# Splitting the adaLN modulation matmuls between the prologue and the first HGRN loop

## The chip, the cores and the metric

The kernel runs on all 8 cores of one Trainium2 chip. Each core works on one prompt of 2048 tokens and on 16 of the 128 decode sequences (8 tokens each), with its own copy of the weights in HBM. The metric is the device time in microseconds (us) of the slowest core.

## What is computed

One decoder layer. A conditioning vector per sequence gives, through one matmul, six modulation vectors: shift, scale and gate for the mixer (sh1, sc1, g1) and for the FFN (sh2, sc2, g2). The first two are needed by the first norm, the other four not before the mixer's output is added.

```
def decoder_layer(x, c, s0, ...):
    mod = (silu(c) @ w_ada + b_ada)[:, None, :]          # w_ada: 1024 x 6144, float32
    sh1, sc1, g1, sh2, sc2, g2 = split(mod, 6)
    h = rmsnorm(x, norm_pre_mix) * (1.0 + sc1) + sh1
    zq, zf, zi, zg, zu, zv = split(h @ w_in, ...)        # six parts of 512 columns
    oa, s_new = hgrn2_mixer(zq, zf, zi, zg, lb, gnorm_w, s0)
    ob, v_rows = chunk_mlp_mixer(zu, zv, ln_v_g, ln_v_b, w_spatial, b_spatial)
    x = x + g1 * rmsnorm(concat([oa, ob]) @ w_out, norm_post_mix)
    h2 = rmsnorm(x, norm_pre_ffn) * (1.0 + sc2) + sh2
    f = (silu(h2 @ w_gate) * (h2 @ w_up)) @ w_down
    return x + g2 * rmsnorm(f, norm_post_ffn), s_new, v_rows
```

## The kernel before

The program is written out as one list of instructions for each engine, in program order. A small scheduler (`Sched`) keeps, for every buffer, who wrote and read it last, and puts a semaphore wait ahead of an instruction that needs it. Nothing is reordered: each engine executes its list from top to bottom, and a load issued by GpSimd (POOL) is an entry of POOL's list among its arithmetic.

**Prologue.** After small constants, `silu(c)` is transposed to `scT` (128 x 8 x 17: one prompt and 16 samples). Then `w_ada` comes in 24 chunks of 256 columns (L359, loaded by POOL and cast to bf16, 512 KB each) through `adaring`, two slots in the weight arena `warena`. Each chunk has 16 matmuls of 17 columns (L365), which go to PSUM banks 6 (chunks 0 to 11) and 7 (12 to 23). VectorE (DVE) adds the bias into `modT` (L369), and makes the gain tables Gpre, Gpf (L374, L376) and G1f, G2f (L379). G1 and G2 are then spread over all partitions: 32 blocks, each a copy on DVE (L399, L401) and a matmul with the identity (L389), each four evacuated by ACT (L404). Twelve blocks of the same kind follow for the LN vectors and the spatial bias (L409, L413), then the spatial weights.

**Pass start.** 17 token tiles of 128 are worked in three passes of 6, 6 and 5 tiles. A pass loads its tiles (SP queue, L560), and POOL issues two blocks of `w_in`, `w_out` and the first four `wring` slots (L562 to L564, L526); in pass 0 the first of these waits until `adaring` has been read, since both lie in `warena`. `pre_norm` scales, transposes (L482), and applies Gpre and the shift (L500, L504), and the v tokens are projected (L579).

**HGRN loop.** For each of four heads, TensorE (PE) makes q and the forget gate for a group of 512 tokens and then for one of 256 (L542, both through two PSUM banks). ACT forms the gate, DVE a scan (L613), a reciprocal (L620) and a product; POOL forms k (L606), a copy (L618) and the product kdT (L624). Behind the matmuls of a head's last group, `wq_done` has POOL load two more slots of the `wring` (L526).

**After it** come four gate heads (matmuls L542, ACT L637, DVE L639), four heads of u, the v norm, the recurrence by tiles, the output projection, and the FFN with `w_gate`, `w_up` and `w_down`. G1 and Gpf are first used behind the output projection.

Of the kernel before, what the change touches and what calls it, by code (L numbers as in the profile page):

```python
# [9 lines left out]
ALU = mybir.AluOpType  # L10
# [138 lines left out]
def bc(ap, dims):  # L149
    return bass.AP(ap.tensor, ap.offset, [ap.ap[0]] + [list(d) for d in dims])  # L150
# [5 lines left out]
def build_nc(debug=False):  # L156
# [15 lines left out]
    with ExitStack() as es:  # L172
# [183 lines left out]
        wada_v = w_ada.rearrange("(kc p) n -> p kc n", p=128)  # L356
        for ch in range(24):
            r = ch % 2
            S.dma("pool", lambda e, ch=ch, r=r: e.dma_start(out=adaring[:, r], in_=wada_v[:, :, ch * 256:(ch + 1) * 256]), writes=[b_ada[r]])  # L359
            for jj in range(2):  # L360
                j = ch * 2 + jj
                bank = 6 + (j // 24)
                col = (j % 24) * 17
                for kc in range(8):
                    S.op("pe", lambda e, r=r, jj=jj, kc=kc, bank=bank, col=col: e.matmul(  # L365
                        ps[bank][:, col:col + 17], lhsT=adaring[:, r, kc, jj * 128:(jj + 1) * 128], rhs=scT[:, kc, :],
                        start=(kc == 0), stop=(kc == 7)), reads=[b_ada[r], b_scT], writes=[b_ps[bank]], signal=(kc == 7))
        for half in range(2):
            S.op("dve", lambda e, half=half: e.tensor_tensor(  # L369
                out=modT[:, half * 24:(half + 1) * 24, :], in0=ps[6 + half][:, 0:408].rearrange("p (j s) -> p j s", s=17),  # L370
                in1=bc(colv[:, R_BADA + half * 24:R_BADA + half * 24 + 24], [[1, 24], [0, 17]]), op=ALU.add),
                reads=[b_ps[6 + half], b_colv], writes=[b_mod])
        for (dst, mo, ro) in ((Gpre, 8, R_NPRE), (Gpf, 32, R_FPRE)):
            S.op("dve", lambda e, dst=dst, mo=mo: e.tensor_scalar(out=dst[:], in0=modT[:, mo:mo + 8, :], scalar1=1.0, scalar2=None, op0=ALU.add),  # L374
                 reads=[b_mod], writes=[b_G])
            S.op("dve", lambda e, dst=dst, ro=ro: e.tensor_tensor(out=dst[:], in0=dst[:], in1=bc(colv[:, ro:ro + 8], [[1, 8], [0, 17]]), op=ALU.mult),  # L376
                 reads=[b_G, b_colv], writes=[b_G])
        for (dst, mo, ro) in ((G1f, 16, R_NPOST), (G2f, 40, R_FPOST)):
            S.op("dve", lambda e, dst=dst, mo=mo, ro=ro: e.tensor_tensor(out=dst[:], in0=modT[:, mo:mo + 8, :],  # L379
                                                                          in1=bc(colv[:, ro:ro + 8], [[1, 8], [0, 17]]), op=ALU.mult),  # L380
                 reads=[b_mod, b_colv], writes=[b_G])

        lmi = [0]
# [7 lines left out]

        for (Gf, Gb) in ((G1f, G1bc), (G2f, G2bc)):
            for smp in range(2):
# [52 lines left out]
        def rot(name, n=2):  # L446
            v = rr[name] % n
            rr[name] += 1
            return v
# [86 lines left out]
        def wq_done():  # L536
            wq_issue(wq_pos[0] - 1 + 4)
# [9 lines left out]
        for pas in range(3):  # L547
# [38 lines left out]
            for h in range(4):  # L586
                rq = wring_load(win_v, h * 128)
                rf = wring_load(win_v, 512 + h * 128)
                for gi, grp in enumerate(groups):
# [8 lines left out]
                    if gi == len(groups) - 1:  # L598
                        wq_done()
                    ti = rot("th")  # L600
                    S.op("act", lambda e, bf_=bf_, ti=ti, n=n: e.activation(out=thb[ti][:, 0:n], in_=ps[bf_][:, 0:n], func=AF.Tanh, scale=0.5),
# [13 lines left out]
                    if is_s:  # L615
# [401 lines left out]
```

How the kernel before makes its waits and increments, by code:

```python
    def _need(self, eng, tk):  # L52
        if tk is None:
            return
        key, val = tk
        if key == eng:
            if eng == "pe":
                return
            if val > self.cnt[eng]:
                return
        w = self.waited[eng]
        if w.get(key, 0) >= val:
            return
        w[key] = val
        sem = self._sem(key)
        self.lists[eng].append(lambda e, sem=sem, val=val: e.wait_ge(sem, val))
# [9 lines left out]
    def op(self, eng, fn, reads=(), writes=(), signal=True):  # L76
        self._deps(eng, reads, writes)
        if signal:
            self.cnt[eng] += 1
            tk = (eng, self.cnt[eng])
            sem = self.sems[eng]
            self.lists[eng].append(lambda e, fn=fn, sem=sem: fn(e).then_inc(sem, 1))
        else:
            tk = (eng, self.cnt[eng] + 1)
            self.lists[eng].append(lambda e, fn=fn: fn(e))
        for b in reads:
            b.rd.append(tk)
        for b in writes:
            b.lw = tk
            b.rd = []
        return tk
# [1 line left out]
    def dma(self, eng, fn, reads=(), writes=(), final=False):  # L93
# [8 lines left out]
        if self.dcnt[k] > 0:  # L102
            self._need(eng, (k, self.dcnt[k]))
        self.dcnt[k] += 16
        tk = (k, self.dcnt[k])
        sem = self.dsems[k]
        self.lists[eng].append(lambda e, fn=fn, sem=sem: fn(e).then_inc(sem, 16))
        for b in reads:
            b.rd.append(tk)
```

## Time and profile before

| what | value |
|---|---|
| median of the 2 runs | 1605.04 us (1600.0 and 1610.08) |
| the profiled execution's own time | 1601.52 us |
| its span, from first to last instruction, on the slowest core | 1600.0 us |
| spans of the 8 cores | 1586.9 to 1600.0 us |
| PE busy | 1021.2 us, 64% of the span |
| DVE busy | 626.3 us, 39% |
| POOL busy | 531.5 us, 33% |
| ACT busy | 278.6 us, 17% |

Engines in the rows are PE (TensorE matmul), PEld (TensorE weight load), DVE, ACT, POOL and SP; a q behind the name is the engine's DMA queue. `out<-in` are the program's names, L359 is line 359 of the kernel. Two names hide several things: `arena` holds the buffers of the mixer, `warena` the weights and `adaring`. All rows are of core 0, the slowest.

### The profile page before, as it was taken

The page shows a single profiled execution, that of the slowest core. Times are in us where ns is not written, and L with a number is a line of the kernel's source. Part 1 is how long each engine was busy: PE and PEld are TensorE (multiplying, and loading weights), DVE is VectorE, ACT ScalarE, POOL GpSimd, SP SyncE. Part 2 cuts the span into 40 slices and gives each one's busy share as a digit, 9 for nine tenths or more (in the row PEclk, how much of TensorE's full clock was granted, in tenths as well). Part 3 has the DMA queues.
Part 4 walks back from the last instruction along what each step waited for, and adds up shares of the span by engine and source line. Part 5 has one row for each costly group of instructions (what it writes and reads, how often), then busy time and mean ns, then how long its engine had stood idle before and what let it go on. Part 6 is the DMA issues. An engine that isn't in the chain of part 4 may idle for free.

```text
span 1600.0 us, 18908 instructions; the slowest of 8 cores (1586.9 to 1600.0 us)
## 1 busy us (share of the span) xinstructions
PE 1021.2 (64%) x5683; PEld 572.9 (36%) x5760; DVE 626.3 (39%) x1025; ACT 278.6 (17%) x577; POOL 531.5 (33%) x618
## 2 busy tenths in 40 slices
PE   1117757656588885566656588887456634677787
PEld 0115424422354532333432345543322421344343
DVE  0003492644533311383654533311272664433321
ACT  0002222112111111232111211111221221311111
POOL 2121452114634323343213634323343102543423
PEclk9999788557799998689557899999688555789999
DMA  8999046000199923747000099951946060079961
GB/s 151 127 127 132 1 48 58 1 0 1 19 129 130 131 54 97 140 40 66 1 0 1 1 123 134 127 76 58 195 40 66 8 179 19 1 80 126 128 81 62
DMA packets 254421, 118.29 MB, mean 74 GB/s; under 512 B 189921, under 2 KB 238177, under 8 KB 254322
## 3 DMA queue, kind: packets, MB, share of 16 engines
q0 software_dynamic: 231024, 89.67, 50.1%
q1 hardware_dynamic: 23298, 27.40, 5.3%
q8 instruction: 49, 0.80, 0.2%
q14 instruction: 50, 0.41, 0.1%
HBM read 192.81 MB, written 13.89 MB: 129 GB/s over the span
## 4 chain that ended last, share of the span: by engine, by line
PE 43%; DMA 18%; DVE 13%; issue 12%; POOL 8%; ACT 4%; DVEq 1%; SPq 0%; POOLq 0%; ACTq 0%
PE ps L542 18%; PE ps L961 10%; DMA warena<-w_ada 6%; DMA wring<-w_gate 6%; PE ps L805 3%; POOL aT L504 3%; POOL xres L906 2%; PE ps L776 2%; PE ps L579 2%; DMA wring<-w_up 2%; PE ps L761 2%; PE ps L389 2%; DVE arena L613 1%; DMA o_ss<-xsr 1%; PE ps L914 1%
## 5 line engine op out<-in xcount | busy, mean ns | idle before, releaser
L542 PE MATMUL ps<-aT,wring 128*128 128x512 bf16 (+2 forms) x2832 | 480.8, 328 | 144.9 <-DMA wring<-w_gate 35.4
L542 PEld LDWEIGHTS ps<-aT,wring 128*128 128x128 bf16 x2880 | 264.6, 100 | 361.7 <-issue 200.1
L961 PE MATMUL ps<-warena,arena 128*128 128x512 bf16 x731 | 164.9, 386 | 9.3 <-DMA warena<-w_down 7.6
L947 DVE SCALAR_TENSOR_TENSOR ftmp<-ftmp,ps 128x512 f32<-128x512 f32 (+2 forms) x132 | 70.3, 532 | 234.6 <-ACT ftmp L945 232.3
L526 POOL DMA_DIRECT2D wring<-w_gate x66 | 58.8, 891 | 239.8 <-PE ps L542 239.8
L482 PE MATMUL ps<-ident,xsr 128*128 128x128 f32 x272 | 55.5, 378 | 124.7 <-DVE xsr L471 124.6
L945 ACT ACTIVATE ftmp<-ps 128x512 f32<-128x512 f32 (+2 forms) x132 | 62.4, 473 | 390.4 <-PE ps L542 372.0
L961 PEld LDWEIGHTS ps<-warena,arena 128*128 128x128 bf16 x748 | 73.9, 99 | 99.6 <-issue 14.8
L906 POOL TENSOR_TENSOR xres<-ftmp,xres 128x512 f32<-128x512 f32 x68 | 86.1, 1266 | 41.6 <-DVE ftmp L903 36.7
L482 PEld LDWEIGHTS ps<-ident,xsr 128*128 128x128 f32 x272 | 47.0, 200 | 134.4 <-issue 134.4
L504 POOL TENSOR_TENSOR aT<-ftmp,modT 128x512 bf16<-128x512 f32 x68 | 76.0, 1133 | 24.7 <-DVE ftmp L500 19.9
L953 DVE SCALAR_TENSOR_TENSOR arena<-ftmp,ps 128x512 bf16<-128x512 f32 (+2 forms) x132 | 70.3, 532 | 29.3 <-PE ps L542 17.2
L891 ACT ACTIVATE junk<-ps 128x512 bf16<-128x512 f32 x68 | 40.6, 597 | 224.2 <-PE ps L961 153.9
L894 DVE TENSOR_TENSOR rstd<-ssq 128x1 f32<-128x1 f32 x34 | 13.7, 403 | 158.9 <-ACT junk L891 158.9
L765 POOL TENSOR_TENSOR st<-st,nhalf 128x4 f32<-128x4 f32 x17 | 17.2, 1009 | 175.7 <-DVE st L763 175.7
L365 PE MATMUL ps<-scT,warena 128*128 128x17 bf16 x384 | 13.9, 176 | 92.9 <-DMA warena<-w_ada 92.9
L898 POOL TENSOR_TENSOR rstd<-rstd,nhalf 128x1 f32<-128x1 f32 x34 | 18.7, 550 | 141.7 <-DVE rstd L896 141.7
L526 POOL DMA_DIRECT2D wring<-w_up x66 | 58.6, 888 | 12.0 <-PE ps L542 11.6
L620 DVE RECIPROCAL arena<-arena 128x512 f32<-128x512 f32 (+2 forms) x24 | 58.1, 2420 | 3.9 <-DVE arena L613 3.6
L526 POOL DMA_DIRECT2D wring<-w_in x48 | 43.5, 910 | 46.8 <-PE ps L542 46.2
L839 PE MATMUL ps<-wsT,warena 128*128 128x128 bf16 x68 | 9.9, 299 | 63.8 <-DVE warena L833 55.6
L359 POOL DMA_DIRECT2D warena<-w_ada x24 | 21.2, 885 | 87.5 <-PE ps L365 87.2
(159 smaller groups left out, 1314.7 us busy)
## 6 DMA issues: line engine op xcount, KB each, us to landing
wring<-w_gate POOLq DMA_DIRECT2D x66, 256.0 KB, 6.8
wring<-w_up POOLq DMA_DIRECT2D x66, 256.0 KB, 7.5
warena<-w_down POOLq DMA_DIRECT2D x66, 256.0 KB, 7.9
warena<-w_ada POOLq DMA_DIRECT2D x24, 512.0 KB, 7.0
wring<-w_in POOLq DMA_DIRECT2D x48, 256.0 KB, 5.2
xres<-xp SPq DMA_DIRECT2D x16, 512.0 KB, 12.1
yp<-xres SPq DMA_DIRECT2D x16, 512.0 KB, 2.6
warena<-w_in POOLq DMA_DIRECT2D x6, 1024.0 KB, 19.9
```

What stands on the lines that cost most here:

```text
L482: S.op("pe", lambda e, r=r, c=c, cc=cc, bank=bank: e.transpose(out=ps[bank][:, cc * 128:(cc + 1) * 128], in_=xsr[:, r, c * 128:(c + 1) * 1 ...
L504: S.op("pool", lambda e, half=half, k=k, li=li, s_ap=s_ap, pat=pat, kw=kw, opat=opat, okw=okw: e.tensor_tensor(out=aT[:, half * 4:half * 4 ...
L526: S.dma("pool", lambda e, r=r, src_v=src_v, col0=col0: e.dma_start(out=wring[:, r], in_=src_v[:, :, col0:col0 + 128]), writes=[b_wring[r]])
L542: S.op("pe", lambda e, kc=kc: e.matmul(ps[bank][:, 0:n], lhsT=wring[:, r, kc, :], rhs=aT[:, kc, c0:c0 + n], start=(kc == 0), stop=(kc == 7 ...
L620: S.op("dve", lambda e, ti=ti, n=n: e.reciprocal(out=Pinv[ti][:, 0:n], in_=Pb[ti][:, 0:n]), reads=[b_Pb[ti]], writes=[b_Pi[ti]])
L805: S.op("pe", lambda e, kc=kc, li=li, bank=bank: e.matmul(ps[bank][:, :], lhsT=aT[:, kc, li * 128:(li + 1) * 128], rhs=wz_v[:, kc * 512:(kc ...
L891: S.op("act", lambda e, half=half, col=col: e.activation(out=junk[:, half * 512:(half + 1) * 512], in_=ps[banks[half]][:, :], func=AF.Squa ...
L906: S.op("pool", lambda e, half=half, k=k, li=li: e.tensor_tensor(out=xres[:, li, half * 512:(half + 1) * 512], in0=ftmp[:, k, :], in1=xres[ ...
L945: S.op("act", lambda e, bg=bg, k=k, n=n: e.activation(out=ftmp[:, k, 0:n], in_=ps[bg][:, 0:n], func=AF.Tanh, scale=0.5), reads=[b_ps[bg]], ...
L947: S.op("dve", lambda e, bg=bg, k=k, n=n: e.scalar_tensor_tensor(out=ftmp2[:, k, 0:n], in0=ftmp[:, k, 0:n], scalar=1.0, in1=ps[bg][:, 0:n], ...
L953: S.op("dve", lambda e, bu=bu, k=k, n=n, j=j, c0=c0: e.scalar_tensor_tensor(out=actT(j, c0, n), in0=ftmp2[:, k, 0:n], scalar=0.5, in1=ps[b ...
L961: S.op("pe", lambda e, j=j, li=li, half=half, bank=banks[half]: e.matmul(ps[bank][:, :], lhsT=actT(j, li * 128, 128), rhs=wd_sb(j)[:, half ...
```

## The change

The 24 chunks become a function `mod_chunks`, the bias addition `mod_evac`, the gains `gain_pre` and `gain_post`. The prologue runs chunks 0 to 7 only (sh1 and sc1), evacuates those 16 columns and makes Gpre. In pass 0, chunks 8 + 4h to 11 + 4h are written behind the matmuls and the `wring` loads of head h of the HGRN loop. The rest (two evacuations, Gpf, G1f, G2f, the 32 blocks of G1 and G2) becomes `mod_part2_finish`, which runs in pass 0 between the HGRN loop and the gate heads.

```diff
-        for ch in range(24):
-            r = ch % 2
-            S.dma("pool", lambda e, ch=ch, r=r: e.dma_start(out=adaring[:, r], in_=wada_v[:, :, ch * 256:(ch + 1) * 256]), writes=[b_ada[r]])
...
+        def mod_chunks(chs):
+            for ch in chs:
+                r = ch % 2
+                S.dma("pool", lambda e, ch=ch, r=r: e.dma_start(out=adaring[:, r], in_=wada_v[:, :, ch * 256:(ch + 1) * 256]), writes=[b_ada[r]])
+                for jj in range(2):
+                    j = ch * 2 + jj
+                    bank = 6 + (j // 24)
+                    col = (j % 24) * 17
+                    for kc in range(8):
+                        S.op("pe", lambda e, r=r, jj=jj, kc=kc, bank=bank, col=col: e.matmul(
...
+        mod_chunks(range(8))
+        mod_evac(6, 0, 16)
+        gain_pre(Gpre, 8, R_NPRE)
...
-        for (Gf, Gb) in ((G1f, G1bc), (G2f, G2bc)):
+        def mod_part2_finish():
+          mod_evac(6, 16, 8)
+          mod_evac(7, 24, 24)
+          gain_pre(Gpf, 32, R_FPRE)
+          gain_post(G1f, 16, R_NPOST)
+          gain_post(G2f, 40, R_FPOST)
+          for (Gf, Gb) in ((G1f, G1bc), (G2f, G2bc)):
...
                     if gi == len(groups) - 1:
                         wq_done()
+                        if pas == 0:
+                            mod_chunks(range(8 + 4 * h, 12 + 4 * h))
...
+            if pas == 0:
+                mod_part2_finish()
             for h in range(4):
                 rg = wring_load(win_v, 1536 + h * 128)
```

Lines move by up to 19: L359 becomes L360, L365 L366, L389 L398, L526 L541, L542 L557, L606 L623, L618 L635, L624 L641. The order of instructions shows what that does on two engines.

POOL at the end of head 0 of the HGRN loop, before (`arena` is k, P and kdT of the group; 512 is the large group, 256 the small one; in brackets the semaphores waited for):

```order
L624 TENSOR_TENSOR arena<-arena 128x512 [waits s_pool,s_dve]
L526 DMA wring<-w_in 128x8x128 [waits s_dma27,s_pe]
L526 DMA wring<-w_in 128x8x128 [waits s_dma28,s_pe]
L606 TENSOR_SCALAR arena<-arena 128x256 [waits s_act,s_pool]
L618 COPY PL<-arena 128x4 [waits s_dve]
```

POOL at the same place, after the change:

```order
L641 TENSOR_TENSOR arena<-arena 128x512 [waits s_pool,s_dve]
L541 DMA wring<-w_in 128x8x128 [waits s_dma27,s_pe]
L541 DMA wring<-w_in 128x8x128 [waits s_dma28,s_pe]
L360 DMA warena<-w_ada 128x8x256 [waits s_dma24]
L360 DMA warena<-w_ada 128x8x256
L360 DMA warena<-w_ada 128x8x256 [waits s_dma17,s_pe]
L360 DMA warena<-w_ada 128x8x256 [waits s_dma18,s_pe]
L623 TENSOR_SCALAR arena<-arena 128x256 [waits s_act,s_pool]
L635 COPY PL<-arena 128x4 [waits s_dve]
```

Four loads stand between the pair of `wring` loads and the small group's work; the third and the fourth wait for PE to have read the first and the second.

PE between head 0 and head 1 of the loop, before:

```order
L542 MATMUL ps<-aT,wring 128x256 [waits s_act]
L542 MATMUL ps<-aT,wring 128x256 x7
L542 MATMUL ps<-aT,wring 128x256 [waits s_act]
L542 MATMUL ps<-aT,wring 128x256 x7
L542 MATMUL ps<-aT,wring 128x512 [waits s_dma29,s_act]
```

PE at the same place, after the change (s_dma17 to s_dma20 are the four chunk loads):

```order
L557 MATMUL ps<-aT,wring 128x256 [waits s_act]
L557 MATMUL ps<-aT,wring 128x256 x7
L366 MATMUL ps<-scT,warena 128x17 [waits s_dma17]
L366 MATMUL ps<-scT,warena 128x17 x15
L366 MATMUL ps<-scT,warena 128x17 [waits s_dma18]
L366 MATMUL ps<-scT,warena 128x17 x15
L366 MATMUL ps<-scT,warena 128x17 [waits s_dma19]
L366 MATMUL ps<-scT,warena 128x17 x15
L366 MATMUL ps<-scT,warena 128x17 [waits s_dma20]
L366 MATMUL ps<-scT,warena 128x17 x15
L557 MATMUL ps<-aT,wring 128x512 [waits s_dma29,s_act]
```

The matmuls of four chunks, each with a wait for its load, now stand ahead of the next head's. The same happens behind heads 1, 2 and 3.

PE behind the last head, after the change (before, the gate's matmuls L542 followed the last head directly):

```order
L366 MATMUL ps<-scT,warena 128x17 [waits s_dma22]
L366 MATMUL ps<-scT,warena 128x17 x15
L398 MATMUL ps<-ident,Lm 128x128 [waits s_dve] x8
L398 MATMUL ps<-ident,Lm 128x128 [waits s_dve,s_act]
L398 MATMUL ps<-ident,Lm 128x128 [waits s_dve] x3
```

The blocks of G1 and G2, each waiting for its copy on DVE, come between the last chunk and the gates.

## Rows read from the trace of the kernel before

**Rows 1.** The page: span, and the chain that ended last, by line
```profile
span 1600.0 us, 18908 instructions; the slowest of 8 cores (1586.9 to 1600.0 us)
...
PE ps L542 18%; PE ps L961 10%; DMA warena<-w_ada 6%; DMA wring<-w_gate 6%; PE ps L805 3%; POOL aT L504 3%; POOL xres L906 2%; PE ps L776 2%; PE ps L579 2%; DMA wring<-w_up 2%; PE ps L761 2%; PE ps L389 2%; DVE arena L613 1%; DMA o_ss<-xsr 1%; PE ps L914 1%
```

**Rows 2.** Waits, 0 to 260 us: total us, times, longest us
```profile
PE ps L365 <- DMA warena<-w_ada: 92.9, 24, 13.7
```

**Rows 3.** Timeline, prologue: start us, us, engine, line, xcount, [idle before <-releaser]
```profile
54.56 0.58 PE L365 MATMUL ps<-scT,warena 128*128 128x17 bf16 x16 [4.13 <-DMA warena<-w_ada]
...
62.66 0.58 PE L365 MATMUL ps<-scT,warena 128*128 128x17 bf16 x16 [3.33 <-DMA warena<-w_ada]
63.78 0.87 POOL L359 DMA_DIRECT2D warena<-w_ada  x1 [3.03 <-PE ps L365]
...
120.22 0.58 PE L365 MATMUL ps<-scT,warena 128*128 128x17 bf16 x16 [2.99 <-DMA warena<-w_ada]
...
121.46 0.92 POOL L562 DMA_DIRECT2D warena<-w_in  x1 [7.09 <-PE ps L365]
...
123.95 0.36 DVE L399 COPY Lm<-G1f 128x128 f32<-128x128 f32 x2
...
145.54 0.23 DVE L409 COPY Lm<-colv 128x128 f32<-128x128 f32 x1 [0.59 <-PE ps L389]
```

**Rows 4.** Timeline, start of the token projection and of the HGRN loop
```profile
178.96 11.61 PE L579 MATMUL ps<-warena,aT 128*128 128x512 bf16 x47 [0.22 <-issue]
...
190.41 5.49 PE L542 MATMUL ps<-aT,wring 128*128 128x512 bf16 x31
```

**Rows 5.** Timeline, heads 0 and 1 of the HGRN loop
```profile
197.68 3.35 DVE L620 RECIPROCAL arena<-arena 128x512 f32<-128x512 f32 x1
...
201.18 1.51 POOL L624 TENSOR_TENSOR arena<-arena 128x512 bf16<-128x512 f32 x1 [3.28 <-DVE arena L620]
...
202.64 1.89 POOL L526 DMA_DIRECT2D wring<-w_in  x2
...
205.87 0.72 POOL L624 TENSOR_TENSOR arena<-arena 128x256 bf16<-128x256 f32 x1 [0.77 <-DVE arena L620]
...
213.57 1.83 POOL L526 DMA_DIRECT2D wring<-w_in  x2
```

**Rows 6.** Timeline, gate heads 1 to 3, then u
```profile
239.53 4.47 PE L542 MATMUL ps<-aT,wring 128*128 128x512 bf16 x16 [5.58 <-DVE arena L639]
...
244.98 2.76 PE L542 MATMUL ps<-aT,wring 128*128 128x512 bf16 x16 [0.98 <-DVE arena L639]
...
248.74 2.76 PE L542 MATMUL ps<-aT,wring 128*128 128x512 bf16 x15 [1.00 <-DVE arena L639]
...
252.51 11.10 PE L542 MATMUL ps<-aT,wring 128*128 128x512 bf16 x63 [1.01 <-DVE arena L639]
```

**Rows 7.** DMA issues at 121 and 127 us: KB each, us to landing
```profile
warena<-w_in POOLq DMA_DIRECT2D x1, 1024.0 KB, 11.4
...
wring<-w_in POOLq DMA_DIRECT2D x1, 256.0 KB, 32.3
```

**Rows 8.** DMA issues, prologue and 202 to 204 us; rate, 58 to 78 us, slices 0.5 us
```profile
warena<-w_ada POOLq DMA_DIRECT2D x24, 512.0 KB, 7.0
...
warena<-w_ada POOLq DMA_DIRECT2D x1, 512.0 KB, 6.4
...
wring<-w_in POOLq DMA_DIRECT2D x1, 256.0 KB, 4.9
...
wring<-w_in POOLq DMA_DIRECT2D x2, 256.0 KB, 5.1
...
GB/s 22 60 143 142 179 194 194 107 17 77 133 168 178 189 173 99 37 97 128 167 179 187 177 82 28 56 150 189 173 197 182 68 25 39 117 151 177 193 198 151
```

**Rows 9.** Head 3's matmuls; busy us, granted clock, DMA share, GB/s over the stretch
```profile
219.02 7.23 PE L542 MATMUL ps<-aT,wring 128*128 128x512 bf16 x32 [3.77 <-DMA wring<-w_in]
...
190.40:252.50 62.10, 38.84 (x189) 19.84 (x192) 44.28 (x40) 17.36 (x33) 24.60 (x36) 0.86 0.49 47
```

More of the change, by code:

```diff
@@ L356, in build_nc @@
         wada_v = w_ada.rearrange("(kc p) n -> p kc n", p=128)
-        for ch in range(24):
-            r = ch % 2
-            S.dma("pool", lambda e, ch=ch, r=r: e.dma_start(out=adaring[:, r], in_=wada_v[:, :, ch * 256:(ch + 1) * 256]), writes=[b_ada[r]])
[L360 to L374, printed above, removed]
+        def mod_chunks(chs):
[8 more added lines that the diff above has]
+                        S.op("pe", lambda e, r=r, jj=jj, kc=kc, bank=bank, col=col: e.matmul(
+                            ps[bank][:, col:col + 17], lhsT=adaring[:, r, kc, jj * 128:(jj + 1) * 128], rhs=scT[:, kc, :],
+                            start=(kc == 0), stop=(kc == 7)), reads=[b_ada[r], b_scT], writes=[b_ps[bank]], signal=(kc == 7))
@@ new lines, in mod_evac, with gain_pre @@
+        def mod_evac(bank, j0, nj):
+            col = (j0 % 24) * 17
+            S.op("dve", lambda e: e.tensor_tensor(
+                out=modT[:, j0:j0 + nj, :], in0=ps[bank][:, col:col + nj * 17].rearrange("p (j s) -> p j s", s=17),
+                in1=bc(colv[:, R_BADA + j0:R_BADA + j0 + nj], [[1, nj], [0, 17]]), op=ALU.add),
+                reads=[b_ps[bank], b_colv], writes=[b_mod])
+        def gain_pre(dst, mo, ro):
+            S.op("dve", lambda e: e.tensor_scalar(out=dst[:], in0=modT[:, mo:mo + 8, :], scalar1=1.0, scalar2=None, op0=ALU.add),
@@ L375, in build_nc, with gain_post @@
                  reads=[b_mod], writes=[b_G])
-            S.op("dve", lambda e, dst=dst, ro=ro: e.tensor_tensor(out=dst[:], in0=dst[:], in1=bc(colv[:, ro:ro + 8], [[1, 8], [0, 17]]), op=ALU.mult),
+            S.op("dve", lambda e: e.tensor_tensor(out=dst[:], in0=dst[:], in1=bc(colv[:, ro:ro + 8], [[1, 8], [0, 17]]), op=ALU.mult),
                  reads=[b_G, b_colv], writes=[b_G])
-        for (dst, mo, ro) in ((G1f, 16, R_NPOST), (G2f, 40, R_FPOST)):
-            S.op("dve", lambda e, dst=dst, mo=mo, ro=ro: e.tensor_tensor(out=dst[:], in0=modT[:, mo:mo + 8, :],
-                                                                          in1=bc(colv[:, ro:ro + 8], [[1, 8], [0, 17]]), op=ALU.mult),
+        def gain_post(dst, mo, ro):
+            S.op("dve", lambda e: e.tensor_tensor(out=dst[:], in0=modT[:, mo:mo + 8, :],
+                                                  in1=bc(colv[:, ro:ro + 8], [[1, 8], [0, 17]]), op=ALU.mult),
```

## Prediction

> **What bounds the kernel now.** I read four views. First the page: a span of 1600.0 us, and a chain of waits in which TensorE work is spread over many lines while the transfers of `w_ada` take 6% [rows 1]. No single engine bounds the whole; the change touches only the start, so the first 250 us are what counts. Second, the waits of that stretch: TensorE waits 92.9 us for `w_ada` in 24 waits, one per chunk [rows 2]. Third, the order in time. The reader should see a queue of two: the matmuls of a chunk last 0.58 us, GpSimd issues the next load into the freed half 0.5 us later (63.24 to 63.78), and so one chunk is done every 4.1 us; chunk 7 ends at 54.56 + 0.58 = 55.1 us, chunk 23 at 120.8 us [rows 3]. Behind it, from 123.95 to 145.54 us, the 32 broadcast blocks of G1 and G2 go back and forth between VectorE and TensorE; the LN blocks follow. The token projection (L579) starts at 178.96 us, the HGRN loop (L542) at 190.41 us [rows 4].
>
> Fourth, the loop itself. A head takes 10.9 us: its pairs of `wring` loads are issued at 202.64 and 213.57 us [rows 5]. It is paced by VectorE (scan, reciprocal 3.35 us, products), with TensorE a head ahead. Note where GpSimd issues that pair: behind the product of the large group (201.18 us), so 202.64 − 190.41 = 12.2 us after TensorE began the head. After the loop come four gate heads at 3.76 us each and, at 252.51 us, the matmuls of u [rows 6]. TensorE executes in order from there, so I measure the change at that point and carry the shift to the end.
>
> **The change, part by part.**
>
> *Taken from the start.* Sixteen chunks: 120.8 − 55.1 = 65.7 us. The G1/G2 blocks: 145.54 − 123.95 = 21.6 us. Of the 3.15 us from chunk 23 to the first block [rows 3], about half is the second evacuation and the gains that move: 1.5 us, an estimate from that stretch. Sum 88.8 us, if nothing else holds the projection. The cover is the weight loads (5.2 MB) issued right behind the last early chunk: the first `w_in` block lands 11.4 us after issue, the last `wring` load 32.3 us after [rows 7]. Issued from 55.8 us they land by some 67 and 94 us; they are wanted at 90.2 and 101.6 us. That is hidden, by 7 us at its closest. Loop start: 190.4 − 88.8 = 101.6 us.
>
> *Put into the loop.* No byte is added: the same 16 loads of 512 KB and 256 matmuls move. But TensorE's order now has the four chunks of a batch between the matmuls of one head and those of the next, and TensorE cannot pass a chunk that has not landed. GpSimd has the four loads behind the `wring` pair, and the third waits until TensorE has read the first. So the batch is walked from T, the moment when the pair is issued:
> - the pair lands at T + 4.9 and about T + 6.2 (4.9 to 5.3 us from each issue [rows 8]);
> - both first chunks are queued behind it. In the middle of a chunk the rate is some 185 GB/s [rows 8], 2.8 us for 512 KB: T + 9.0 and T + 11.8;
> - the third is issued 1.2 us after the first landed (matmuls 0.58, signal 0.5), T + 10.2. Its landing takes 7.0 us in the median and 6.4 at the short end [rows 8]; with little queued before it I take the short end, T + 16.6;
> - the fourth is issued at T + 13.0 and lands at T + 19.6;
> - with its matmuls TensorE is free at T + 20.3.
>
> From a head's start to T it is 12.2 us in the first head. In the others TensorE comes from idling. The row for that is 219.02 us: after 3.77 us of waiting, 32 matmuls took 7.23 us where 31 took 5.49 before, and the granted clock from the loop to u is 0.86 [rows 4, 9]: the first matmuls run at 1.2 GHz, not 2.4. That adds 1.7 us, so 13.9 us (bounds: no loss, 12.2; both matmul groups of the head at half clock, 15.6). The Trainium skill, "TensorE: Matmul & The Clock Gate", section "HAM oscillation — how this bites in real kernels", speaks against the change: it describes a kernel whose matmul groups are shorter than the wait for the next slice, so that every group starts at the lower clock. By that rule each of the later heads loses, as the row shows; without it the sum would be 5.1 us less.
>
> Loop: 12.2 + 3 × 13.9 + 4 × 20.3 = 135.1 us, where 62.1 us stood before from the loop's start to u, gates included. Queued behind the loads on GpSimd is the small group's work (0.7 us for its product [rows 5], under 2 us in all). It starts at T + 14 and is done by T + 16; the next user is the next head, from T + 20, so it costs nothing. SP's queue is not passed by anything. VectorE's work on the small group ends near T + 2, and then VectorE is idle: its 10.9 us per head no longer pace the loop.
>
> *Put behind the loop.* Evacuation, gains and the 32 blocks need the last chunk. From its end: 2.4 us to the first block (3.15 less the evacuation of the first columns, which is done earlier), 21.6 us of blocks, 0.4 us for the last: 24.4 us. The gates' matmuls are in TensorE's order behind them and cannot begin. Before, the gates' start lay under the loop's VectorE work; now all four stand in the open: 4 × 3.76 = 15.0 us.
>
> **Sum.** u starts at 101.6 + 135.1 + 24.4 + 15.0 = 276.1 us, against 252.5: 23.6 us later. Against the profiled execution's own 1601.5 us that is **1625 us**. The two runs shown have a median of 1605.0, 3.5 us above the profiled one; that is noise to me. The reason in one line: what was one transfer every 4.1 us with nothing else to do becomes four transfers with a start-up and a drain, four times over, and TensorE stands through each.
>
> **The rivals.**
>
> *Slower transfers.* If a batch moves at the pace of the start (65.7 / 16 = 4.1 us per 512 KB, the pair counted as one), it takes 2.5 us until data flows, 5 × 4.1 and 0.7: 23.7 us, 3.4 more. With the clock low through each later head (5.1 us more) the total is 23.6 + 13.6 + 5.1 = 42.3: 1644 us. For it: eight cores load at once in both places. Against it: in the start the rate falls to 20 to 60 GB/s between chunks [rows 8], so the 4.1 us hold pauses of the queue of two, which I have already counted as waits.
>
> *Quicker transfers: not slower than before.* The place is the batch; the break-even is 14.4 us (20.3 − 23.6 / 4). Nearest lower bound: a 512 KB chunk behaves like 256 KB of `wring` (4.9 us, half of 2.8 behind another). Then the chunks land at T + 7.4, 8.8, 13.5 and 14.9, the batch is 15.6 us, and the time 1625 − 4 × 4.7 = 1606 us. Against it stand 24 chunks with a median of 7.0 us. The Trainium skill, "DMA: Bandwidth & Descriptors", section "Anatomy of one DMA — SWDGE (gpsimd) path", fits 2.0 us plus bytes at 436 GB/s: 3.2 us for a chunk, by which the batch would be some 11 us and the time about 1588 us, an estimate from that page; the rows here, 4.9 us for half the bytes, do not bear it out.
>
> *The loads overlap as the words of the change say.* If the chunks never held TensorE, only the transfer time would count: 16 × 4.1 + 4 × 4.1 = 82 us after the first T, a loop of 94 instead of 135 us, and 1584 us. For it: the transfer engines are busy for only 0.49 of that stretch now [rows 9]. Against it: GpSimd's pair comes 12.2 us after TensorE began the head, and the order leaves TensorE nothing else to do.
>
> **How the numbers follow.** Forecast 0.66 (its own range 1614 to 1634: the clock 5 us either way, a batch 1 us either way), slower transfers 0.20, quicker 0.10, overlap 0.04. The range 1606 to 1646 leaves out the overlap, half of the quicker case and a little at both other ends. A measurement of this kernel tells about 2% (32 us) from no change. Slower by more than that: the slower-transfer case and the top of the forecast, 0.24. Faster by more: 0.03. Within: 0.73.
>
> **What would show it.** In the profile of the changed kernel: the loop's first matmul at 101 to 103 us (else the prologue's 88.8 is wrong); then four stretches of about 20 us, from the pair's issue to the next head's matmuls, in which TensorE waits on `w_ada`; 13 to 14 us before each pair; a broadcast stretch of about 24 us in which only VectorE and TensorE alternate; u near 276 us; and from there on the same durations as before. The prediction is wrong if a chunk lands much sooner or later than 6.4 to 7.0 us after its issue, or if something after u takes up the shift.

## The result: 1.028 times the time before

The changed kernel takes 1.0277 times the time of the kernel before, with an interval of 1.0245 to 1.031. On the 1601.5 us of the profiled execution that is about 1646 us (1641 to 1651), where 1625 was forecast. The recorded range ended at 1646, so the measured time lies on its very edge; it lies outside the forecast's own range of 1614 to 1634. It is slower by more than 2%, which had a chance of 0.24. The median of its executions is 1647.2 us; four longer ones are in no comparison, three in which one half of the chip had a lower clock and one of 1662.9 us. Below, the microseconds of a comparison are differences of such ratios times 1601.5. With intervals of 0.3% on each side, such a difference is uncertain by some 7 us, and by up to 11 where an interval is wider.

The profiled execution of the changed kernel lasted 1652.2 us. Its page: span, the chain that ended last, and the chunk loads (KB each, median us to landing).

```profile
span 1650.7 us, 18964 instructions; the slowest of 8 cores (1613.7 to 1650.7 us)
...
PE ps L557 18%; PE ps L980 9%; DMA warena<-w_ada 8%; DMA wring<-w_gate 5%; DMA wring<-w_up 4%; PE ps L824 3%; POOL xres L925 2%; PE ps L795 2%; PE ps L594 2%; POOL aT L519 2%; PE ps L780 2%; PE ps L398 2%; DMA o_ss<-xsr 1%; DVE arena L630 1%; PE ps L497 1%
...
warena<-w_ada POOLq DMA_DIRECT2D x24, 512.0 KB, 10.0
```

Against [rows 1] the chain has more of `w_ada`, 8% where it was 6%. The same 24 loads have a median of 10.0 us to landing, where they had 7.0 [rows 8]. And the cores end further apart: the spans of this execution differ by 37 us, those of the profiled one before by 13 (over nine executions 24 to 42 us, median 35; over 42 executions of the kernel before 11 to 39, median 19). The spans by core show who is late:

```profile
core 4: 1649.8 us, clock 0.794
core 5: 1650.7 us, clock 0.797
...
core 7: 1613.7 us, clock 0.804
```

Cores 4 and 5 end at 1650, the other six at 1614 to 1627. The metric is that of the slowest, so these two set it. It shows at u already: its matmuls begin between 281.3 and 286.5 us on the other six and at 303.3 and 303.5 on these two; before, between 250.7 and 256.5 on all eight. All rows of the changed kernel below are of core 5 unless another is named. Its waits, first 330 us (total us, times, longest us), and two stretches of it (length, then busy us of the five engines, granted clock, DMA share, GB/s): the HGRN loop of pass 0, and all that follows u.

```profile
PE ps L366 <- DMA warena<-w_ada: 163.0, 24, 21.6
```

```profile
102.00:264.00 162.00, 35.53 (x386) 21.04 (x384) 38.09 (x34) 13.64 (x25) 35.60 (x48) 0.59 0.60 65
...
303.00:1650.00 1347.00, 926.08 (x4982) 503.51 (x4982) 551.43 (x903) 241.73 (x511) 460.36 (x522) 0.81 0.52 70
```

TensorE waits 163.0 us for `w_ada` where it waited 92.9 [rows 2]: the loads were to go under the work of the loop, and the waits for them have grown. In the loop TensorE works 35.5 of 162 us, and the transfer engines are busy for only 0.60 of it. The work behind u is not touched: it begins 303.5 us into a span of 1650.7 and so takes 1347.2 us; before it was 1600.0 − 252.5 = 1347.5 us [rows 1, 6]. These are two different cores, each the slowest of its execution. In the mean of the eight cores that work takes 1340 us after and 1339 before, so it did not take up the shift; a single core's differs by up to 12 us either way.

The timeline of TensorE from the last early chunk to u (start us, us, engine, line, xcount, [idle before <-releaser]):

```profile
55.10 0.58 PE L366 MATMUL ps<-scT,warena 128*128 128x17 bf16 x16 [4.12 <-DMA warena<-w_ada]
...
91.05 11.33 PE L594 MATMUL ps<-warena,aT 128*128 128x512 bf16 x48
102.22 5.49 PE L557 MATMUL ps<-aT,wring 128*128 128x512 bf16 x32
129.30 0.58 PE L366 MATMUL ps<-scT,warena 128*128 128x17 bf16 x16 [21.59 <-DMA warena<-w_ada]
131.94 0.58 PE L366 MATMUL ps<-scT,warena 128*128 128x17 bf16 x16 [2.06 <-DMA warena<-w_ada]
137.98 0.58 PE L366 MATMUL ps<-scT,warena 128*128 128x17 bf16 x16 [5.46 <-DMA warena<-w_ada]
140.64 0.58 PE L366 MATMUL ps<-scT,warena 128*128 128x17 bf16 x16 [2.08 <-DMA warena<-w_ada]
141.07 6.91 PE L557 MATMUL ps<-aT,wring 128*128 128x512 bf16 x32
...
181.29 7.27 PE L557 MATMUL ps<-aT,wring 128*128 128x512 bf16 x32
...
223.01 6.90 PE L557 MATMUL ps<-aT,wring 128*128 128x512 bf16 x32
...
262.91 0.58 PE L366 MATMUL ps<-scT,warena 128*128 128x17 bf16 x16 [2.27 <-DMA warena<-w_ada]
266.28 4.93 PE L398 MATMUL ps<-ident,Lm 128*128 128x128 f32 x16 [2.79 <-DVE Lm L414]
...
286.74 4.70 PE L557 MATMUL ps<-aT,wring 128*128 128x512 bf16 x16
...
303.52 11.21 PE L557 MATMUL ps<-aT,wring 128*128 128x512 bf16 x64 [1.01 <-DVE arena L658]
```

and GpSimd's loads of the first batch with the pairs that open the other three, same columns:

```profile
114.44 1.90 POOL L541 DMA_DIRECT2D wring<-w_in  x2
116.31 1.78 POOL L360 DMA_DIRECT2D warena<-w_ada  x2
130.53 0.88 POOL L360 DMA_DIRECT2D warena<-w_ada  x1 [12.45 <-PE ps L366]
133.17 0.87 POOL L360 DMA_DIRECT2D warena<-w_ada  x1 [1.76 <-PE ps L366]
154.74 1.84 POOL L541 DMA_DIRECT2D wring<-w_in  x2
...
195.33 1.84 POOL L541 DMA_DIRECT2D wring<-w_in  x2
...
236.68 1.83 POOL L541 DMA_DIRECT2D wring<-w_in  x2
```

The reader sees one batch walked through. The pair goes out at T = 114.44, two chunks behind it, and then nothing can be issued until the first chunk has landed and been read: 129.30. The third and fourth go out at 130.53 and 133.17 and are read at 137.98 and 140.64. TensorE's next head starts at 141.07, 26.6 us after T; meanwhile it has worked 2.3 us. The same batch on core 7, a core that ends early, TensorE and then GpSimd:

```profile
121.17 0.58 PE L366 MATMUL ps<-scT,warena 128*128 128x17 bf16 x16 [16.43 <-DMA warena<-w_ada]
...
132.46 0.58 PE L366 MATMUL ps<-scT,warena 128*128 128x17 bf16 x16 [2.50 <-DMA warena<-w_ada]
132.88 8.10 PE L557 MATMUL ps<-aT,wring 128*128 128x512 bf16 x32
```

```profile
111.48 1.89 POOL L541 DMA_DIRECT2D wring<-w_in  x2
```

Here the first chunk is read 9.7 us after T (14.9 on core 5), and the batch takes 21.4 us. The instructions are the same; what differs is how fast the bytes come. From T to the next head (for the last batch, to the end of its matmuls) the four batches take 86.7 to 89.5 us in sum on the six cores that end early, and 107.7 us on cores 4 and 5.

### The profile page after: what moved, and what is told of

Read it like the earlier page. It is cut to its first block, busy times and chain, and to the rows that moved or that the text cites. A ratio compares the mean times of both kernels' runs of the same rounds, so it can differ in the third digit from the quotient of the medians.

```text
span 1650.7 us, 18964 instructions; the slowest of 8 cores (1613.7 to 1650.7 us)
## 1 busy us (share of the span) xinstructions
PE 1031.0 (62%) x5760; PEld 571.5 (35%) x5760; DVE 623.8 (38%) x1026; ACT 279.1 (17%) x577; POOL 530.9 (32%) x618
## 4 chain that ended last, share of the span: by engine, by line
PE 41%; DMA 21%; DVE 13%; issue 11%; POOL 8%; ACT 4%; DVEq 1%; SPq 0%; POOLq 0%; ACTq 0%
PE ps L557 18%; PE ps L980 9%; DMA warena<-w_ada 8%; DMA wring<-w_gate 5%; DMA wring<-w_up 4%; PE ps L824 3%; POOL xres L925 2%; PE ps L795 2%; PE ps L594 2%; POOL aT L519 2%; PE ps L780 2%; PE ps L398 2%; DMA o_ss<-xsr 1%; DVE arena L630 1%; PE ps L497 1%
## 5 line engine op out<-in xcount | busy, mean ns | idle before, releaser
L557 PE MATMUL ps<-aT,wring 128*128 128x512 bf16 (+2 forms) x2880 | 491.7, 330 | 116.1 <-DMA wring<-w_gate 34.0
L557 PEld LDWEIGHTS ps<-aT,wring 128*128 128x128 bf16 x2880 | 264.5, 100 | 342.8 <-issue 184.7
L541 POOL DMA_DIRECT2D wring<-w_gate x66 | 58.8, 891 | 243.1 <-PE ps L557 243.1
L366 PE MATMUL ps<-scT,warena 128*128 128x17 bf16 x384 | 13.9, 175 | 163.0 <-DMA warena<-w_ada 163.0
L519 POOL TENSOR_TENSOR aT<-ftmp,modT 128x512 bf16<-128x512 f32 x68 | 75.6, 1127 | 24.9 <-DVE ftmp L515 19.6
L784 POOL TENSOR_TENSOR st<-st,nhalf 128x4 f32<-128x4 f32 x17 | 17.2, 1009 | 176.3 <-DVE st L782 176.3
L628 DVE COPY vout<-arena 128x8 f32<-128x8 f32 (+2 forms) x24 | 20.4, 849 | 133.8 <-ACT arena L620 119.1
L366 PEld LDWEIGHTS ps<-scT,warena 128*128 128x128 bf16 x384 | 12.2, 104 | 165.4 <-issue 165.4
L541 POOL DMA_DIRECT2D wring<-w_in x48 | 43.5, 909 | 79.7 <-PE ps L557 79.4
L541 POOL DMA_DIRECT2D wring<-w_up x66 | 58.6, 888 | 11.8 <-PE ps L557 11.4
```

The costliest lines, as they stand in the source:

```text
L519: S.op("pool", lambda e, half=half, k=k, li=li, s_ap=s_ap, pat=pat, kw=kw, opat=opat, okw=okw: e.tensor_tensor(out=aT[:, half * 4:half * 4 ...
L541: S.dma("pool", lambda e, r=r, src_v=src_v, col0=col0: e.dma_start(out=wring[:, r], in_=src_v[:, :, col0:col0 + 128]), writes=[b_wring[r]])
L557: S.op("pe", lambda e, kc=kc: e.matmul(ps[bank][:, 0:n], lhsT=wring[:, r, kc, :], rhs=aT[:, kc, c0:c0 + n], start=(kc == 0), stop=(kc == 7 ...
```

## The experiments

Each edit is made to the changed kernel unless it says otherwise. What each theory expected stands as it was written before the run.

### Leave the late chunks out

```diff
                         wq_done()
-                        if pas == 0:
-                            mod_chunks(range(8 + 4 * h, 12 + 4 * h))
```

> Chunks 8 to 23 are left out altogether, loads and matmuls, so four of the six modulation vectors are not what they should be; all else is as in the change. It shows what the late chunks cost in all. Theory: the loop takes 48 us again, u starts near 190 us and the time is about 1538 us, some 105 to 110 us below the change: four batches of 20 us in the forecast, 25 or more on the slowest core. Rival (the loss comes from elsewhere, the clock or the finish): the time falls by less than 80 us.

Measured: 0.9616 (0.9573 to 0.9659). The late chunks cost 1.0277 − 0.9616 = 6.6%, 106 us. In the prologue the same 16 chunks cost 65.7 us. The head of the loop and u, on core 0:

```profile
99.78 5.49 PE L557 MATMUL ps<-aT,wring 128*128 128x512 bf16 x32
...
188.41 5.54 PE L557 MATMUL ps<-aT,wring 128*128 128x512 bf16 x32 [1.01 <-DVE arena L656]
```

So the prologue's part of the working stands (loop from 99.8, forecast 101.6), and everything that went wrong is in the batches.

### All late chunks in one row behind the loop

```diff
-                        if pas == 0:
-                            mod_chunks(range(8 + 4 * h, 12 + 4 * h))
...
             if pas == 0:
+                mod_chunks(range(8, 24))
                 mod_part2_finish()
```

> The sixteen late chunks stand in one row behind the HGRN loop, ahead of the finish, and none inside the loop. Theory (the four start-ups and drains cost the time): the loop goes back to some 48 us, the sixteen chunks take 7 us and 15 times 4.1 us, the finish 24 us and the gates 15 us, so u starts near 259 us and the time is about 1607 us, 37 below the change. Rival (late chunks are slow wherever they stand, since pairs of cores load at once): each chunk takes 6 us or more and the time stays above 1630 us.

Measured: 1.0051 (1.0025 to 1.0078), 36 us less than the change. No chunk lies beside a head any more, and that is the better place. First and last chunk and u, on core 5:

```profile
160.71 0.58 PE L366 MATMUL ps<-scT,warena 128*128 128x17 bf16 x16 [22.69 <-DMA warena<-w_ada]
...
225.91 0.58 PE L366 MATMUL ps<-scT,warena 128*128 128x17 bf16 x16 [2.08 <-DMA warena<-w_ada]
...
260.80 11.21 PE L557 MATMUL ps<-aT,wring 128*128 128x512 bf16 x64 [1.00 <-DVE arena L657]
```

u starts at 260.8 us (259 was expected). In a row a chunk takes (225.91 − 160.71) / 15 = 4.35 us, and there is one start-up instead of four. "Interleaved" was worth nothing here, because the order let nothing run beside a batch.

### The late finish alone

All 24 chunks and their evacuations go back to the prologue; gains and blocks stay behind the loop.

```diff
-        mod_chunks(range(8))
-        mod_evac(6, 0, 16)
+        mod_chunks(range(24))
+        mod_evac(6, 0, 24)
+        mod_evac(7, 24, 24)
...
-                        if pas == 0:
-                            mod_chunks(range(8 + 4 * h, 12 + 4 * h))
```

> All 24 chunks and the bias additions stay in the prologue as before; only the gains and the 32 blocks of G1 and G2 move behind the HGRN loop. Theory (moving the finish gains nothing, as it stands in the open in both places): 23 us are taken from the start and some 24 us come back, with a little for the gates that no longer lie under the loop: 1600 to 1606 us. Rival (part of the finish hides under the loop's work): 1580 to 1590 us.

Measured: 1.0006 (0.9979 to 1.0032), as the theory said. The 21.6 us of blocks cost as much behind the loop as in front of it. With the first two runs it leaves the batches alone as the cause.

### Half the bytes

Each late chunk loads only four of its eight slices of 128 rows; the matmuls stay.

```diff
+        def mod_chunks(chs, nk=8):
...
-... out=adaring[:, r], in_=wada_v[:, :, ch * 256:(ch + 1) * 256] ...
+... out=adaring[:, r, 0:nk], in_=wada_v[:, 0:nk, ch * 256:(ch + 1) * 256] ...
...
+                            mod_chunks(range(8 + 4 * h, 12 + 4 * h), 4)
```

> As the change, but each late chunk loads only half its rows (256 KB instead of 512 KB; the other half of the slot is old data, so four of the six modulation vectors are not what they should be); the matmuls and the number of loads stay. Theory (what the forecast's walk missed is that the two cores of a pair share their transfer rate): a batch falls from 22 to 27 us to about 16 us, 1610 to 1620 us, and the cores' loop lengths lie closer together than in the change. Rival (fixed latencies of the loads make the batch): less than 12 us gained, above 1633 us.

Measured: 1.007 (1.0039 to 1.01), 33 us less than the change, 8.3 us per batch, for 1 MB less written in each. That is 126 GB/s (with the uncertainty of 7 us, 105 to 160), where the prediction worked with 185. For the 2.1 MB of a whole batch the difference of the two rates is 16.6 − 11.3 = 5.3 us, four times 21 us: the size of the miss. But these are times of the slowest core. In the two profiled executions the batch falls from 23.2 to 17.6 us in the mean of all cores and batches, 5.6 us or 187 GB/s: for the mean core the forecast's rate was right, and 126 is what the slowest core gets. On core 5 of the change some 10 us of a batch (26.9 − 16.6) don't scale with the chunks' bytes.

### Two loads ahead of the head's arithmetic

The first two loads of each batch are issued at the head's start instead of behind its product; `mod_chunks` then leaves out the loads that are already issued.

```diff
...
             for h in range(4):
+                if pas == 0:
+                    ada_load(8 + 4 * h)
+                    ada_load(9 + 4 * h)
                 rq = wring_load(win_v, h * 128)
```

> The loads of a batch's first two chunks are written ahead of the head's own work, so that GpSimd issues them before the gate's arithmetic and not behind the wring pair; the other two loads and all matmuls stay. Theory (TensorE stands because the loads are issued late, and four in a row): a batch ends at T + 12.5 us and not 20.3, four times 8 us less or somewhat more where pairs of cores load at once: 1605 to 1615 us. Rival (the batch is bound by the transfer rate alone, wherever the loads are issued): less than 10 us gained, above 1635 us.

Measured: 1.0015 (0.9968 to 1.0061), 42 us less than the change. TensorE, then GpSimd, first batch of core 5:

```profile
98.82 5.49 PE L565 MATMUL ps<-aT,wring 128*128 128x512 bf16 x32
104.15 0.96 PE L374 MATMUL ps<-scT,warena 128*128 128x17 bf16 x32
120.82 0.58 PE L374 MATMUL ps<-scT,warena 128*128 128x17 bf16 x16 [15.71 <-DMA warena<-w_ada]
124.49 0.58 PE L374 MATMUL ps<-scT,warena 128*128 128x17 bf16 x16 [3.09 <-DMA warena<-w_ada]
124.92 7.83 PE L565 MATMUL ps<-aT,wring 128*128 128x512 bf16 x32
```

```profile
111.05 1.84 POOL L549 DMA_DIRECT2D wring<-w_in  x2
112.88 1.77 POOL L362 DMA_DIRECT2D warena<-w_ada  x2
```

The first two chunks are read at 104.15 without a wait. The other two are issued right behind the pair as ever, and 13.9 us after T TensorE is free (26.6 in the change). Core 5 is a quick one in this execution: there the late cores are 2 and 3, with 17.2 to 18.9 us for each of their first three batches, and u starts 19.6 us apart. Even so, some 42 of the 106 us that the late chunks cost was the place of two issues per batch in GpSimd's list. The Trainium skill, "DMA: Bandwidth & Descriptors", section "Rules for kernel authors", says to issue early, compute, and wait late; the row shows what half of that is worth.

### The pair behind the chunks

```diff
-                        wq_done()
                         if pas == 0:
                             mod_chunks(range(8 + 4 * h, 12 + 4 * h))
+                        wq_done()
```

> As the change, but the four chunk loads of a batch are written ahead of the pair of wring loads. Theory (the first chunk lands late because half a megabyte is queued ahead of it and the neighbour reads too): the batch gets 3 to 5 us shorter, the pair still lands before its head needs it, 1625 to 1632 us. Rival (the first chunk's wait is a fixed latency): no gain beyond 5 us.

Measured: 1.0098 (1.0064 to 1.0133), 29 us less than the change, more than I expected (14 to 21). On core 3 the chunks go out at 110.28, the first is read 5.9 us later, and the batch takes 128.57 − 110.28 = 18.3 us (21.7 on that core in the change). u starts at 272.6 us in the median core, 284.0 in the change (2.9 us per batch), and at 283.6 on the slowest, where it was 303.5. The 512 KB of the pair, which the next head does not need yet, stood ahead of bytes that TensorE was waiting for. That the slowest core gains almost twice what the median gains is not explained by the order in the queue.

### The late chunks from SBUF

The 16 late chunks are copied from a resident buffer (`xres`) of the same shape and type, instead of from `w_ada` in HBM; their values are not the weights'.

```diff
+                if ch < 8:
+                    ...
+                else:
+                    S.dma("pool", lambda e, ch=ch, r=r: e.dma_start(out=adaring[:, r], in_=xres[:, 0:4, :]...[:, :, r * 256:(r + 1) * 256]),
+                          reads=b_x[0:4], writes=[b_ada[r]])
```

> As the change, but the sixteen late chunks are copied from the token tiles that lie in SBUF (same size, same 1 KB rows, same cast, same queue and waits), so that they read nothing from HBM; four of the six modulation vectors are therefore not what they should be. Theory (cores lengthen each other's batches by reading from HBM at once): every core's batch falls to 18 to 21 us, the loop lengths of the eight cores lie within 6 us of each other where the change has 22, and the time is 1615 to 1625 us. Rival (the batch is long by its queue and by GpSimd, wherever the data come from): batches of 22 to 27 us stay, with their spread, and the time stays above 1635 us.

Measured: 1.0145 (1.0112 to 1.0178), 21 us less than the change: about 1625 us, the forecast. A batch takes 19.0 to 21.3 us, 20.2 in the mean, and the loops of the eight cores, from the first head to the last chunk, lie 3.5 us apart in length, 20.0 in the change. u starts between 269.1 and 278.5 us, 9.5 us apart and 275.9 in the mean (forecast 276.1); in the change it is 22 us. That a batch is so close to the forecast's 20.3 is luck in its parts: the first chunk is read 10.0 us after T in the mean (forecast 9.0), the third and fourth are read 5.6 us after their issue (forecast 6.4 and 6.6). The rate while the first batch moves, in slices of 0.8 us on core 5 of the change (113 to 145 us), of 0.75 us on core 7 of the change, and of 0.75 us on core 0 of this run (both 110 to 140 us):

```profile
GB/s 0 0 0 0 11 100 137 53 71 103 117 123 133 142 122 129 161 179 157 118 61 33 15 5 86 148 108 125 123 120 157 191 194 74 0 0 0 0 0 0
```

```profile
GB/s 0 0 0 0 45 125 178 165 168 128 153 173 188 169 178 193 158 74 6 68 175 142 159 124 148 167 187 188 53 4 0 0 0 0 0 0 0 0 0 0
```

```profile
GB/s 0 0 0 0 0 0 58 146 109 16 55 129 156 194 198 199 196 197 199 184 57 7 165 173 174 167 131 173 174 171 90 0 0 0 0 0 0 0 0 0
```

Without HBM the first two chunks come at close to 200 GB/s behind the pair; with it, core 5 gets 100 to 140 through most of the same stretch. So the excess over the forecast comes with the source of the bytes, and not with the queue, the issue or the cast, which are the same. But core 7 reads HBM as well and gets mostly 150 to 190: not every core is held back.

Which part of HBM? Two cores that are neighbours (0 and 1, 2 and 3, 4 and 5, 6 and 7) are late together. In nine executions of the change the two slowest cores were neighbours in six, and spans of neighbours differ by 8.4 us in the mean, those of other pairs of cores by 15.4. In four executions with the chunks from SBUF it was one of four, 9.6 and 10.4 us. Which neighbours are late changes from run to run (4 and 5 most often, also 2 and 3). In the profiled executions of two other versions it is a pair again: 2 and 3 with two loads ahead, 6 and 7 with half the bytes; with the pair of `wring` loads behind the chunks it is core 5 alone. The Trainium skill, "HBM Reference", section "Specifications (TRN2)", says that the two cores of a pair share one bandwidth and gives some 358 GB/s to each when both stream. The first part agrees with these spans. The figure is not what the rows show: the 141 GB/s written that a core gets with all eight loading (next experiment), from float32 into bf16, is 282 GB/s read. That two neighbours are slow because their batches happen to coincide fits all of this, but each core's trace has its own zero, so it wasn't measured; a run in which only one core of each pair loads would settle it and wasn't made.

### Three slots in the prologue (edit to the kernel before)

```diff
...
-            r = ch % 2
+            r = ch % 3
```

> The kernel before with a ring of three slots instead of two, nothing else. Theory (the 4.1 us per chunk of the prologue are the turnaround of two slots, with pauses in the transfer between chunks): a chunk every 3.0 to 3.4 us and 12 to 20 us less than before, 1581 to 1589 us. Rival (4.1 us is the rate that two cores of a pair get when both load): no change, within 4 us of before.

Measured: 0.9944 (0.9911 to 0.9977), 9 us less than before; neither side was right. With a third slot most of the pauses in the rate are gone: before (core 0) and with three slots (core 4), 50 to 110 us in slices of 1.5 us:

```profile
GB/s 113 170 102 146 153 42 155 165 76 179 103 131 181 55 171 149 60 173 131 133 186 55 141 177 83 178 101 135 186 31 127 191 74 172 130 73 177 110 139 180
```

```profile
GB/s 131 150 145 194 137 96 145 154 168 128 139 152 140 166 157 172 104 128 134 134 140 156 143 141 177 178 72 163 172 113 106 131 133 137 149 157 131 165 141 57
```

But the period falls only from 4.1 to 3.7 us a chunk (core 4: chunk 8 at 55.65, chunk 23 at 111.48 us), since the rate between the former pauses falls as well: slices without a pause had mostly 130 to 190 GB/s, now most have 130 to 170. In the prediction the 4.1 us counted as holding pauses of the queue, and 185 GB/s as the rate between them. The part of the 4.1 us that a third slot takes away is a tenth.

### A lag: loads one station ahead, matmuls one station later

Three slots in the ring and one more chunk in the prologue. Each group of three late chunks is loaded at one station (pass start; heads 0, 2, 3; gate 1) and its matmuls are written at the next, with a head or two between; the finish follows the gates.

```diff
+            if pas == 0:
+                ada_load(range(9, 12))
             pre_norm(tiles, sflags, Gpre, 0)
...
-                            mod_chunks(range(8 + 4 * h, 12 + 4 * h))
+                            if h == 0:
+                                mod_chunks(range(9, 12), False)
+                                ada_load(range(12, 15))
+                            elif h == 2:
+                                mod_chunks(range(12, 15), False)
+                                ada_load(range(15, 18))
...
+                            if h == 1:
+                                mod_chunks(range(18, 21), False)
+                                ada_load(range(21, 24))
+                            elif h == 3:
+                                mod_chunks(range(21, 24), False)
```

> A version meant to be better than both: the ring has three slots, nine chunks stay in the prologue, and the fifteen late ones come in five batches of three whose loads are issued two heads ahead of their matmuls (the first batch with the pass's weight loads; matmuls behind heads 0, 2, 3 and gate heads 1 and 3); the finish stands behind the gates. Theory (TensorE stood because it came to a chunk right after its load was issued): the loop stays near 50 to 55 us, gates and last batches take 20 to 25 us, the finish 24, u starts near 200 us: 1540 to 1560 us. Rival (the transfers cannot keep up with the loop, 1.5 MB of chunks and 0.5 MB of weights per head, and TensorE stands as long): 1590 us or more.

Measured: 0.971 (0.9666 to 0.9753), 1555 us, as expected. In this run (e6_lag) the bias was added to two columns (chunk 8's) after their bank had been used again. The second form (e6b_lag) adds it in the prologue:

```diff
-        mod_evac(6, 0, 16)
+        mod_evac(6, 0, 18)
...
-          mod_evac(6, 16, 8)
+          mod_evac(6, 18, 6)
```

> The version with three slots, nine early chunks and loads issued two heads ahead, with the bias of all eighteen early columns added before their bank is used again. The time of e6_lag again: 1550 to 1560 us, 45 us below the kernel before.

Measured: 0.9776 (0.9713 to 0.9839), the same within the intervals: 80 us less than the change and some 36 us less than the kernel before (26 to 46; 45 was expected). Not all of that is the lag: the third slot alone was worth 9 us above. Its waits on core 5, from the loop to the finish (100 to 215 us), and that stretch:

```profile
PE ps L372 <- DMA warena<-w_ada: 35.3, 12, 4.8
```

```profile
100.00:215.00 115.00, 69.03 (x503) 42.39 (x502) 52.55 (x78) 22.46 (x41) 36.44 (x48) 0.70 0.84 91
```

35.3 us of waits, none over 4.8, where the change has 125.9 us in its loop; transfer engines busy for 0.84 of the stretch instead of 0.60, 91 instead of 65 GB/s. This is what the words of the change describe: TensorE and the loads now do run at once.

### The blocks as well, between the tiles of the recurrence

In the lagged kernel the blocks of G1 and G2 become four groups, each written behind a tile of the recurrence, with its copies made at once by VectorE.

```diff
...
                 chainB(li)
+                if pas == 0 and idx < 4:
+                    g_blocks(*((G1f, G1bc, 0), (G1f, G1bc, 1), (G2f, G2bc, 0), (G2f, G2bc, 1))[idx])
```

> As e6b_lag, and the blocks of G1 and G2 leave the open: VectorE makes eight at a time in the idle xsr buffers, and their matmuls stand in the recurrence of pass 0, one group behind each of the first four tiles, in a PSUM bank that is free there. Theory (the 24 us of the finish stand in the open only because nothing else is in the order of TensorE there, while TensorE waits for VectorE in the recurrence): 15 to 20 us less than e6b_lag, 1533 to 1542 us. Rival (the recurrence is paced so tightly that the blocks lengthen it by as much): within 5 us of e6b_lag.

Measured: 0.9738 (0.9697 to 0.9779), 6 us below the lag alone, within the intervals; the expected 15 to 20 us didn't come. The same matmuls (L802, now L801) of two successive tiles on core 3, with the lag alone, and with the blocks, where a group's matmuls are L421:

```profile
252.87 1.84 PE L802 MATMUL ps<-ones,arena 128*128 128x1 f32 x8 [0.95 <-ACT arena L800]
...
263.87 1.84 PE L802 MATMUL ps<-ones,arena 128*128 128x1 f32 x8 [0.95 <-ACT arena L800]
```

```profile
221.65 1.84 PE L801 MATMUL ps<-ones,arena 128*128 128x1 f32 x8 [0.30 <-ACT arena L799]
...
229.29 2.05 PE L421 MATMUL ps<-ident,xsr 128*128 128x128 f32 x8 [3.97 <-DVE xsr L417]
...
238.20 1.84 PE L801 MATMUL ps<-ones,arena 128*128 128x1 f32 x8 [0.95 <-ACT arena L799]
```

A tile's step is 11.0 us in the first and 16.6 in the second. Four steps longer by some 5.5 us eat the 20 us of blocks (193.07 to 213.39 us in the lagged kernel). It was the same mistake as in the change, on a small scale: the groups were put behind a chain that VectorE and TensorE walk in turn, and both engines have to do the group before the chain goes on (TensorE waits 3.97 us for the group's copy). Of the versions that compute the layer in full it has the lowest time, 2.6% below the kernel before, though not clearly below the lag alone.

## Why the prediction was right, and where it wasn't

The recorded range held by a tenth of a microsecond, and only because it reached up to the rival of slower transfers; the forecast of 1625 was 21 us too low. Most of its terms were right, and one was not.

**Prologue: right.** Chunk 7 starts at 55.10 (forecast to be done at 55.1, it is at 55.7), the projection at 91.05 (90.2), the loop at 102.22 (101.6). No weight load held it.

**From a head's start to its pair: right.** 12.2, 13.7, 14.0 and 13.7 us where 12.2 and three times 13.9 were put down. The heads that follow a wait take 6.91, 7.27 and 6.90 us for 32 matmuls instead of 5.49, and the granted clock of the loop is 0.59, 0.86 before [rows 9]. The loss per group that the prediction took from [rows 4, 9], 1.7 us, is 1.4 to 1.8.

**Behind the loop: nearly right.** From the last chunk to the gates 286.74 − 263.49 = 23.3 us (24.4), the gates 16.8 us (15.0, because the first runs 4.70 us instead of 2.76). Together 0.7 us off.

**The batch: the term that failed.** Four times 20.3 = 81.2 us was forecast; on core 5 it is 26.6 + 26.6 + 27.7 + 26.8 = 107.7 us, 26.5 us more, and on core 4 as much; on the other six it is 86.7 to 89.5, 5 to 8 us more. On core 5 the rest of the sum misses by less than 2 us, and 303.5 − 276.1 = 27.4 is the whole miss of u. The form of the batch was right to the instruction: pair, two chunks, a wait, two more. Wrong were two durations in it, and that they were taken as alike on all cores. The step from 2.8 us for 512 KB at some 185 GB/s to T + 9.0 took the rate from the middle of a chunk on one core [rows 8]. The first chunk was read at T + 13.6 to T + 14.9 on cores 4 and 5, at T + 9.7 to T + 13.4 on the others; on core 5 this is 20 of the 26.5 us. And the third and fourth were given 6.4 and 6.6 us from their issue, the short end; they took 7.4 to 9.6 on core 5, 5.7 to 8.4 on the six. The prediction named landings much later than 7.0 us as a sign that it is wrong; the median of all is 10.0. The runs with half the bytes (126 GB/s on the slowest core, 187 in the mean) and with the bytes from SBUF (21 us less, the forecast's sum met) both put most of the miss into the rate at which the late cores get their bytes from HBM.

**The wrong core.** The working was made for one core with typical rows. Before, u begins within 6 us on all eight. In the change it begins within 22, later than before by 32 us on the median core and by 52 on the slowest. So of the 27.4 us by which u on the slowest core missed the forecast, the median core has 7.9, and 19.5 are the spread. That each batch is a burst which may fall together with the neighbour's is the likely reason, argued above and not measured. What is reported is the slowest core, and the prediction gave no term for that. (The spans differ by more than u does, since the work behind u also lasts between 1332 and 1347 us on the eight cores; that part was there before, 1335 to 1348.)

**The rivals.** *Slower transfers* gave 1644, and about 1646 came. Its mechanism is half right: it is the transfers, its batch of 23.7 us is near the mean of the eight cores (23.2), and the argument that I held against it (the 4.1 us of the prologue are pauses of the queue) fell with the third slot, which won 0.4 of the 4.1 us. But it also charged a lower clock through each head, 5.1 us that did not come, and a pace alike on all cores, where two cores needed 27 us a batch; that its number came so close is luck. *Quicker transfers* is ruled out: even from SBUF a batch is 19.0 to 21.3 us, and the break-even was 14.4. *Overlap* came in none of the batches as written; the lag shows that it was to be had with another order (80 us away, third slot included).

**The chances.** Slower by over 2% had 0.24, and "within" 0.73. The forecast of 23.6 us stood 8 us from the bound, and the price of the loads under eight cores' load was the least known term; that pair of facts deserved more than 0.24 on the upper side. The upper side came.

## What to carry to other kernels

A load that is moved into a loop only overlaps if its issue stands ahead of work and its first reader behind that work, on every engine whose list it passes; put at one place, issue and reader make a stop with its own start-up and drain, here four of 21 to 28 us for what took 65.7 us in a row. Price the transfers of such a stop for the core that ends last (here some 126 GB/s written, where the mean of the cores had 187), not with a good slice of one core. And where the slowest core is the metric, add a term for the spread that such stops bring between cores (u's start: 6 us before, 22 after).

## What the runs showed of the hardware

- The rate that a core gets for casting loads from HBM differs between cores of one execution: the pair and the first chunk, 1 MB written, took 9.7 us on core 7 and 14.9 on core 5. From SBUF loads of the same form reach 196 to 199 GB/s written, and u's start spreads by 9.5 instead of 22 us.
- Neighbouring cores are slow together, and which ones changes between executions: the two slowest were neighbours in six of nine executions of the change, with spans 8.4 us apart in the mean where other pairs had 15.4. Why is not shown.
- A third slot in the load ring gives 0.4 us of 4.1 per chunk: the pauses fill, and the rate between them falls; 512 KB in 3.7 us are 141 GB/s, with all eight cores loading.
- The order of loads in one queue counts when they are wanted at different times: 512 KB that nobody waited for, issued first, cost 2.9 us per batch on the median core and 5.0 (19.9 / 4) on the slowest.
